# The token gather of a mixture-of-experts step: moved from the head of each expert pair into the pair before it

### Which function is being tuned?

```python
probs = softmax(xt @ w_router + b_router)
top_p, top_e = lax.top_k(probs, 2)
top_p = top_p / sum(top_p)
# for every expert e, over the tokens that chose it:
ys = (silu(xs @ w_gate[e]) * (xs @ w_up[e])) @ w_down[e]     # D = 1024, expert width 3584
out = zeros.at[slot_tok].add(ys * slot_p[:, None])
x = x + g_f * out
y = rmsnorm(x, norm_out)
```

### What does the change do?

The gather of pair p+1 is issued by TensorE inside the down products of pair p: two of its four banks ahead of loads 1 and 2 of the large expert's first half, two ahead of loads 8 and 10 of the small expert. It goes to banks 3 to 6 in place of 0 to 3, and over all 224 columns, as the next pair's variant isn't looked at. The last pair issues one too, whose result nobody reads. The gather of pair 0 stands in front of the loop and ahead of TensorE's wait for the flags. For that, DVE builds the first `pick` matrices, and copies the transposed table `pmT`, before it computes the flags. GpSimd's queue takes over the store and spread of that table from ScalarE's.

```diff
-GATHER_BANKS = (0, 1, 2, 3)
+GATHER_BANKS = (3, 4, 5, 6)
...
 # DVE, before the flags instead of after them
+            v.tensor_copy(pos_tab[:, :, 0:NE], pm_sorted[:, :, 0:NE])
+            link(v.tensor_tensor(pos_tab[:, :, NE:2 * NE], pm_sorted[:, :, 0:NE],
+                                 caps[:].unsqueeze(1).to_broadcast([P, 3, NE]), ALU.subtract))
...
+            dve.wait_ge(on("slots_ready"), 1)
+            pick_matrix(0)
+            empty("turned", v.tensor_copy(pmT[:], wait_bank("turned")[0:2 * NE, 0:NT]))
...
 # ScalarE
             def pair_scalar(p, j, groups):
-                take_batch(p, groups)
                 for s in range(2):
...
+                take_batch(p + 1)
                 act.wait_ge(on("large_out_done"), p + 1)
...
+            act.wait_ge(on("new_stored"), 6 * 16)
+            take_batch(0)
             act.wait_ge(on("flags_ready"), 1)
...
 # TensorE
+            def gather(p, i):
+
+                b = GATHER_BANKS[i]
+                for half in range(2):
+                    d = 2 * i + half
+                    for t in range(3):
+                        ins = t_.matmul(bank[b][:, half * BOTH:(half + 1) * BOTH], h_rows[:, t, d * P:(d + 1) * P],
+                                        pick[t], start=(half == 0 and t == 0), stop=(t == 2), skip_group_check=True)
+                ins.then_inc(on("gathered"), 1)
+
+            pe.wait_ge(on("pick_ready"), 1)
             for bk in range(7):
                 pe.wait_ge(emptied[bk], bank_total[bk])
+            for i in range(len(GATHER_BANKS)):
+                gather(0, i)
             pe.wait_ge(on("flags_ready"), 1)
...
-                gather(p, groups)
...
-                down("large", 0, {4: [("small", 1, g) for g in range(count["small"])]})
-                down("small", 0, {})
+                pe.wait_ge(on("pick_ready"), p + 2)
+                down("large", 0, {4: [("small", 1, g) for g in range(count["small"])]}, {1: 0, 2: 1})
+                down("small", 0, {}, {8: 2, 10: 3})
                 down("large", 1, {})
                 down("small", 1, {})
 
+                pe.wait_ge(on("xg_ready"), p * 4 + 8)
                 pe.wait_ge(on("place_ready"), p * GMAX + GMAX)
```

More of the change, by code:

```diff
@@ L660, in _ @@
             g.tensor_copy(slot_row, slot_row.bitcast(I32)).then_inc(on("slots_ready"), 1)
+            pool.wait_ge(on("pmT_ready"), 1)
+            pool.dma_start(pm_rows, pmT[:]).then_inc(on("pm_rows_stored"), 16)
+            pool.wait_ge(on("pm_rows_stored"), 16)
+            for i, dst in enumerate((posb, wgtb)):
+                spread = pm_rows[i * NE:(i + 1) * NE, :].rearrange("e n -> (e n)").unsqueeze(0)
+                pool.dma_start(dst.rearrange("p e n -> p (e n)"),
+                              spread.to_broadcast([P, NE * NT])).then_inc(on("tables_spread"), 16)
         @block.scalar
@@ L835, in _, with take_batch @@
             rows(2)
[L838 to L844, removed]
+            def take_batch(p):
+                for i, b in enumerate(GATHER_BANKS):
+                    act.wait_ge(on("gathered"), p * 4 + (i + 1))
+                    src = bank[b][:, 0:2 * BOTH].rearrange("p (t n) -> p t n", t=2)
+                    a.activation(xg[:, 2 * i:2 * i + 2, :], src, ACT.Copy).then_inc(on("xg_ready"), 1)
             def pair_scalar(p, j, groups):
-                take_batch(p, groups)
                 for s in range(2):
@@ L1171, in _ @@
             dve.wait_ge(on("pm_ready"), 1)
[L1172 to L1184, removed]
             v.tensor_copy(pos_tab[:, :, 0:NE], pm_sorted[:, :, 0:NE])
@@ L1201, in _ @@
             dve.sem_inc(on("pmT_ready"), 1)
+            link(v.tensor_tensor(moved[:, 0:2], keys[:].unsqueeze(2).to_broadcast([P, 2, NE, NE]),
+                                 order.unsqueeze(1).to_broadcast([P, 2, NE, NE]), ALU.mult))
+            link(v.tensor_reduce(sorted_keys[:], moved[:, 0:2], AX_X, ALU.add))
+            v.tensor_copy(excess[:, 0, :], sorted_keys[:, 1, :])
+            link(v.tensor_tensor(excess[:, 1, :], sorted_keys[:, 1, :], caps[:], ALU.subtract))
+            link(v.tensor_reduce(stat[:, 0:1], excess[:, 1, :], AX_X, ALU.max))
+            link(v.tensor_tensor(excess[:], excess[:], fits[:].unsqueeze(1).to_broadcast([P, 2, NE]), ALU.is_gt))
+            link(v.tensor_tensor(excess[:], excess[:], forms[:].unsqueeze(1).to_broadcast([P, 2, NE]), ALU.mult))
+            v.tensor_reduce(flag_f[:, 0:NE].rearrange("p (a j) -> p a j", a=2),
+                            excess[:].rearrange("p a (j r) -> p a j r", r=2), AX_X, ALU.add)
+            v.tensor_copy(flag_f[:, NE:2 * NE], sorted_keys[:, 0, :])
+            link(v.tensor_scalar(flag_f[:, 2 * NE:2 * NE + 1], stat[:, 0:1], 0.0, 1.0, ALU.is_gt, ALU.add))
+            v.tensor_copy(flag[:], flag_f[:]).then_inc(on("flags_ready"), 1)
             dve.wait_ge(on("flags_ready"), 1)
@@ L1553, in _ @@
             fill("turned", ins)
+            ring_flat = ring[:].rearrange("p s n -> p (s n)")
+            L, S = MOST["large"], MOST["small"]
+            def gather(p, i):
[7 more added lines that the diff above has]
+            pe.wait_ge(on("pick_ready"), 1)
             for bk in range(7):
                 pe.wait_ge(emptied[bk], bank_total[bk])
+            for i in range(len(GATHER_BANKS)):
+                gather(0, i)
             pe.wait_ge(on("flags_ready"), 1)
@@ L1558, in _ @@
             pe.wait_ge(emptied[7], bank_total[7])
[L1560 to L1574, removed]
             def pair_tensor(p, j, groups):
@@ L1603, in bank_free @@
                         pe.wait_ge(on(f"{role}_hidT"), p * 2 * most + (g + 1))
[L1604 to L1607, removed]
-                    else:
-                        pe.wait_ge(on("x_updated"), p * DT + 5)
+                    else:
+                        b = GATE_BANKS[role][g]
+                        pe.wait_ge(on("x_updated"), p * DT + (b + 1))
+                        if b in GATHER_BANKS:
+                            pe.wait_ge(on("xg_ready"), p * 4 + (GATHER_BANKS.index(b) + 1))
                 def expand(role, kind, s, turns):
@@ L1629, in expand, with down @@
                                 ins.then_inc(on(f"{role}_{kind}_done"), step_of(g, groups, MOST[role]))
-                def down(role, s, turns):
+                def down(role, s, turns, gathers={}):
                     groups, most, half = count[role], MOST[role], HALVES[role][s]
@@ L1636, in down @@
                             turn_hid(*turned)
+                        if u in gathers:
+                            gather(p + 1, gathers[u])
                         parts = DOWN_PARTS[u]
```

### What does the profiler show before the change?

One profiled execution on the slowest core, in us unless ns is written; L12 is line 12 of the kernel. 1 busy time (PEld: TensorE's weight loads), 2 busy tenths in 40 slices (PEclk: granted clock), 3 DMA queues, 4 the chain that ended last, 5 costly groups with the idle time before them and its releaser, 6 DMA issues.

```text
span 1341.3 us, 28791 instructions
## 1 busy us (share of the span) xinstructions
PE 1277.4 (95%) x12903; PEld 746.0 (56%) x12904; DVE 219.8 (16%) x597; ACT 124.5 (9%) x247; POOL 36.1 (3%) x125
## 2 busy tenths in 40 slices
PE   7999999999998699999899999999999999999995
PEld 3777788877885433346565534665343555343553
DVE  0299200000005601010110201002010002010002
ACT  2201310000002310000001000001000001000002
POOL 1000100000003200000000000000000000000000
PEclk9899999999999899999999999999999999999998
DMA  9999575556436299999999899999999999999993
GB/s 334 408 402 387 202 277 201 211 174 231 162 121 251 90 406 417 418 420 423 420 407 352 356 365 423 392 381 420 417 418 420 422 419 417 419 418 418 423 419 121
DMA packets 87885, 462.23 MB, mean 345 GB/s; under 512 B 8747, under 2 KB 12119, under 8 KB 52663
## 3 DMA queue, kind: packets, MB, share of 16 engines
q1 hardware_dynamic: 85937, 456.41, 85.1%
q10 hardware_dynamic: 1814, 3.85, 0.8%
HBM read 458.94 MB, written 2.24 MB: 344 GB/s over the span
## 4 chain that ended last, share of the span: by engine, by line
PE 80%; DMA 13%; DVE 2%; issue 2%; POOL 1%; ACT 1%; SPq 0%; DVEq 0%; ACTq 0%; POOLq 0%
PE bank L1624 36%; PE bank L1389 25%; DMA ring<-in_w_exp_down_dram 13%; PE bank L1646 9%; PE bank L1572 2%; PE bank L1358 2%; PE bank L1678 1%; PE bank L1595 1%; PE bank L1286 1%; POOL ROWS L625 1%; SPq L527 0%; DVE xT L957 0%; ACT MIX L890 0%; PE bank L1516 0%; PE bank L1337 0%
## 5 line engine op out<-in xcount | busy, mean ns | idle before, releaser
L1624 PE MATMUL bank<-ring,HT 128*32 128x512 f32 (+1 forms) x5376 | 510.1, 539 | 3.5 <-DMA ring<-in_w_exp_up_dram 3.5
L1624 PEld LDWEIGHTS bank<-ring,HT 128*32 128x32 f32 x5376 | 189.1, 110 | 312.5 <-issue 298.2
L1389 PE MATMUL bank<-HT,ring 128*128 128x264 f32 x1024 | 234.0, 390 | 2.5 <-POOL HT L619 2.5
L1389 PEld LDWEIGHTS bank<-HT,ring 128*128 128x128 f32 x1024 | 195.4, 192 | 43.6 <-issue 10.3
L1646 PE MATMUL bank<-ring,hid_t 128*32 128x256 f32 x2560 | 149.2, 379 | 2.6 <-DMA ring<-in_w_exp_down_dram 2.6
L1646 PEld LDWEIGHTS bank<-ring,hid_t 128*32 128x32 f32 x2560 | 86.2, 110 | 56.3 <-issue 5.6
L1389 PE MATMUL bank<-BIG,ring 128*128 128x264 f32 x480 | 107.3, 386 | 0.0
L1389 PEld LDWEIGHTS bank<-BIG,ring 128*128 128x128 f32 x480 | 91.1, 190 | 15.5
L1646 PE MATMUL bank<-ring,COND 128*32 128x256 f32 x1568 | 89.6, 380 | 9.9 <-DMA ring<-in_w_exp_down_dram 9.7
L1646 PEld LDWEIGHTS bank<-ring,COND 128*32 128x32 f32 x1568 | 50.2, 110 | 47.8 <-DMA ring<-in_w_exp_down_dram 18.5
L1223 DVE TENSOR_TENSOR hid_t<-bank,hid_t 128x512 f32<-128x512 f32 (+1 forms) x22 | 14.2, 643 | 361.0 <-PE bank L1624 360.3
(11 more groups left out here) (230 smaller groups left out, 527.8 us busy)
## 6 DMA issues: line engine op xcount, KB each, us to landing
ring<-in_w_exp_gate_dram SPq DMA_DIRECT2D x64, 1024.0 KB, 15.1
ring<-in_w_exp_up_dram SPq DMA_DIRECT2D x64, 1024.0 KB, 16.2
ring<-in_w_exp_down_dram SPq DMA_DIRECT2D x64, 1024.0 KB, 24.1
ring<-in_w_ada_dram SPq DMA_DIRECT2D x48, 1024.0 KB, 12.9
ring<-in_w_exp_gate_dram SPq DMA_DIRECT2D x64, 768.0 KB, 16.0
ring<-in_w_exp_up_dram SPq DMA_DIRECT2D x64, 768.0 KB, 14.6
ring<-in_w_exp_down_dram SPq DMA_DIRECT2D x32, 1536.0 KB, 25.2
ring<-in_w_in_dram SPq DMA_DIRECT2D x10, 1024.0 KB, 24.9
```

The source lines that it names most:

```text
L1389: ins = t_.matmul(banks_of[label][:, 0:NT], w[:, k, f * P:(f + 1) * P], src(k0 + k), start=(k0 + k == 0), stop=(k0 + k == k_tiles - 1))
L1624: ins = t_.matmul(bank[GATE_BANKS[role][g]][i * GRP:(i + 1) * GRP, 0:cols], xg[:, k, c0:c0 + GRP], w[:, i, :], start=(k == 0), stop=(k == ...
```

### How long did it take before?

| | before |
|---|---|
| time, median of 3 runs (lowest to highest) | 1342.48 us (1340.36 to 1342.65) |
| profiled execution: time / span | 1343.16 us / 1341.3 us |
| PE busy, share of span | 1277.4 us, 95% |
| DVE / ACT / POOL busy | 219.8 / 124.5 / 36.1 us |
| DMA moved, mean rate | 462.23 MB, 345 GB/s |
| chain that ended last | PE 80%, DMA 13%, DVE 2%, issue 2% |
| of it PE gather line L1572 | 2% |

### What was expected?

The prediction took the expert weight stream to set the end, losing time only to full ring slots in the wide pair. Its terms, +1.8 - 7 + 2, gave about -3 us, so 1339 us, 8 in 10 between 1330 and 1346 us.

### What happened to the run time?

The kernel now needs 0.8% more time.

The kernel became slower, by 0.8%: 1353.44 us (median of 4 runs, 1352.3 to 1354.25) against 1342.57 us before in the same series; the ratio is 1.008, 95% interval 1.0062 to 1.0099. The profiled execution has a span of 1352.4 us, before 1341.3 us.

What follows compares the result with a forecast made beforehand.

Steps and rivals of the forecast that it cites:

- The stream of expert weights sets the end: Expert stage: the weight DMA, at 420 GB/s nearly throughout, sets the end; a faster boundary helps only by shortening slot waits.
- The late flags delay the stream by 1.8 us: Start: DVE's work moved ahead of the flags delays the first expert loads, a cost of about 1.8 us on the path.
- Of the stream's 18.5 us loss in the wide pair, 7 us are saved: Second pair: gather leaves its head, ring fills later, in the down products; an estimated 7 of 18.5 us saved.
- The narrow pairs' boundaries gain nothing: Narrow pairs: the stream runs at 420 GB/s there, so TensorE only waits for data sooner; no gain.
- The last pair's useless gather costs 2 us: Last pair: its 9.5 us gather falls where TensorE waits for down weights; an estimated 2 us not caught up.
- The strongest way to the other side: Second pair's down products: gather holds the ring as long as before, nothing saved; late flags and last gather give about 1346.3 us.

### Why was the prediction wrong?

The prediction was 1339 us, faster than before; the kernel took 1353.4 us instead of 1342.6. The main cause is TensorE's hold on the ring of weight slots in the second, wide pair. The gathers, 9.9 us of matmuls each, were put into down products that had too little idle TensorE time for them. Counted from the sort of the table on DVE, the first pair ended 4.4 us later and the second, wide pair 8.3 us later. In the wide pair the ring was full, and its weight stream waited for slots: measured against 420 GB/s it lost 27.3 us around that pair instead of 20.9. With the gathers back at the head of their pairs and all else as changed, the kernel took 1346.9 us (ratio to before 1.0029); with two thirds of the gathers' matmuls left out it took 1344.45 us, no different from before; with only the wide pair's gather moved behind its down products, the work being equal, 1348.1 us.

Point by point:

- *The stream of expert weights sets the end.* Right for the kernel before: its chain ends in a DMA of down weights. After the change it holds up to the last pair's down products, which still begin as their weights land; from there TensorE, with the last gather in them, sets the end. TensorE's busy share, 95% before and 96% after, doesn't show that. The Trainium skill says in "Perfetto Trace Analysis", section "Identifying the Most-Contended Engine", that matmul busy time is no good measure of how close TensorE is to its roofline. Nor does the share tell here which side sets the pace: it moved by one point while the last down products went from waiting for weights to being set by TensorE.
- *The late flags delay the stream by 1.8 us.* The size was right, 2.0 us. But it is no fixed cost: with DVE's old order restored the stream started 2 us earlier and the kernel still took 1353.6 us, since 2 us more were lost at the full ring.
- *Of the stream's 18.5 us loss in the wide pair, 7 us are saved, as the ring fills later, in the down products instead of around the boundary.* This is the step that failed, and by its sign: the loss rose by 6.4 us (from 20.9 us, over a longer stretch than the prediction took). The first half happened: the boundary shrank from 17.0 to 6.9 us and the loss during the gate and up products fell from 15.7 to 11.1 us. The second half cost more than that. The prediction did expect the ring to fill in the down products, but set no price on it. TensorE was busy there for all of the 73.3 us before, so the gather made them 10.5 us longer; SyncE's issues waited 59.7 us for slots held by down products, 49.3 us before, and the loss during the down products rose from 5.1 to 16.1 us.
- What the prediction put at nothing: the gather in the pair before. The first pair's down products wait for weights, which I took for room, but with the gather TensorE was the last there too. The pair ended 4.4 us later, and with DVE's old order restored still 4.1 us later; with the gathers back at the heads, where only the stream was late, 2.1 us later. The wide pair's gate and up products also took 3.6 us longer, part of it because they now began at the lower clock behind the boundary's idle time (last section); another 1.07 us is "issue" in the chain, time in which TensorE waited for nothing that the trace shows.
- *The narrow pairs' boundaries gain nothing.* Right: the boundaries into the third and the fourth pair shrank from 13.5 and 13.4 to 7.5 and 7.1 us (from the start of a placing product to the next expert product), and the stream still reached the last pair's down products 8.6 us late. Nor did the third pair's gather cost anything at the end: its down products grew by 8.8 us while the stream ran at 421 GB/s.
- *The last pair's useless gather costs 2 us.* Too low, though the stretch itself fits: its down products took 72.4 us instead of 70.3. Left out altogether, the kernel took 1349.3 us (ratio 1.0042), 4 to 5 us less by the medians, and those down products 68.6 us, 3.7 us less.
- *The strongest way to the other side: 1346.3 us, if the wide pair saves nothing.* The right mechanism, but with too low a bound: it stopped at no saving, and the loss went up by 6.4 us. The start of the stream, the loss and the last down products add up to 2.0 + 6.4 + 2.0 = 10.4 us; counted from the sort, the two profiles differ by 10.6 us.

The Trainium skill's "Perfetto Trace Analysis", section "Optimization Strategy", says that a kernel with several regimes may gain by interleaving them. Here that lost 11 us: the wide pair's down products were no stretch in which TensorE had time to spare.

### What carries over to other kernels?

Work that is moved from a bubble into a stretch that "waits for data anyway" is free only where that stretch still waits with the work in it: check it pair by pair, the busiest variant first, and compare the moved work with the idle time left there (in the down products before it was none of 73.3 us in the wide pair and 6.5 of 70.3 us in the last). Where a ring feeds the engine, look for the place at which the ring is full: here 10.5 us more of TensorE there became 11.0 us more of lost stream, while 8.8 us more in the third pair, where the stream didn't wait, cost it nothing. Terms that act on the two sides of such a ring don't add: here an earlier start of the stream by 2 us was worth nothing, as TensorE set the pace behind it.

### What did the runs show of the hardware?

The boundary's idle time costs the clock, and the gather at the head of the pair had taken that cost on itself. Windows of 2 us at the boundary into the second pair in the kernel before (columns as above; the granted clock is the third from the end), where the gather runs from 672.2 us:

```profile
672.00:674.00 2.00, 1.80 (x8) 1.81 (x9) 0.14 (x1) 0.00 (x0) 0.00 (x0) 0.77 1.02 418
674.00:676.00 2.00, 2.00 (x7) 2.00 (x7) 2.00 (x6) 0.38 (x1) 0.00 (x0) 0.50 0.98 406
```

And in the kernel after, where the expert products begin at 676.85 us:

```profile
676.00:678.00 2.00, 1.15 (x8) 0.32 (x12) 0.84 (x5) 0.00 (x0) 0.00 (x0) 0.84 0.99 414
678.00:680.00 2.00, 2.00 (x16) 0.66 (x12) 1.05 (x3) 0.00 (x0) 0.00 (x0) 0.50 1.03 420
```

Behind 2.6 us (before) and 2.2 us (after) without a matmul the granted clock fell to 0.50, that is 1.2 instead of 2.4 GHz, and was back at 1.00 from 678 us before and from 682 us after. What ran in between was the gather before and the first expert products after. The Trainium skill has the two levels in "TensorE: Matmul & The Clock Gate", section "What's actually happening". The trace agrees, with 0.50 and 1.00. So a part of what the boundary gained without the gather came back in the products behind it.

Also, the first use of a separate code variant for the last pair showed 6.67 us of "issue" in the chain ahead of its first product, with nothing in the trace that it waited for. What it is was not tried; it cost nothing at the end there, as the pair's down products waited for weights later (68.63 us, TensorE busy for 63.39).
